# Moving the second layer's conditioning product from GpSimd to TensorE, and rebuilding the RMSNorms around token columns

## The chip, the cores and the metric

One core of one Trainium2 chip runs the whole program. The metric is the device time in microseconds; before the change it is 2354.69 us, the median of three runs (2350.09 to 2358.26).

## What is computed

Two layers run over 256 latent and 256 context tokens of width 1024, held feature-major as 8 rows of 128 features by 512 tokens. Each layer needs a conditioning vector of 6 x 1024 numbers for each of two streams, and each of its two sub-layers starts with a modulated RMSNorm.

```python
sc_x = jax.nn.silu(c); sc_c = jax.nn.silu(c_ctx)
for i in range(2):
    m = (sc_x @ ada_w[i] + ada_b[i])[:, None, :]      # ada_w[i]: 1024 x 6144, fp32
    mc = sc_c @ ada_w[i] + ada_b[i]
    # modulate(x, g, shift, scale) = rmsnorm(x, g) * (1 + scale) + shift
    # layer 0: h @ ab_w_in -> conv | attention -> @ ab_w_out, then SwiGLU (2816 wide)
    # layer 1: h @ ssd_w_in -> SSD scans -> @ ssd_w_out, then top-2-of-8 expert SwiGLU
    # every sub-layer: residual add of gate * y
# out = rmsnorm(x, final_g)
```

## The kernel before

Every large product is made of three fp32r matmuls per tile (high x high, high x low, low x high halves, L405 to L407): ScalarE writes the high half of each weight unit (L888), VectorE the low half (L1198), and the units follow each other in a two-deep ring. Layer 0's conditioning comes first: TensorE multiplies the 2-column condition with 12 chunks of 512 columns in plain fp32 (L435) and turns each result row into columns (L443). Layer 1's conditioning is done by GpSimd alongside layer 0's projections, in 24 chunks of 256 columns (L1104 to L1109); TensorE only sums its partitions (L462). A norm squares 8 rows on ScalarE, sums them with 8 fp32 matmuls by a matrix of ones, which also spread the sum over all partitions (L400), takes root and reciprocal of 128x512 values (L854, L1180), scales (L1187), modulates (L875), and splits each row in halves (L866, L1183; in the first norm L1252). The first norm's rows are modulated only after all 12 chunks, and a projection works through its first 128 output columns with all 8 rows before the second.

Of the kernel before, what the change touches and what calls it, by code (L numbers as in the profile page):

```python
# [17 lines left out]
F32 = mybir.dt.float32  # L18
# [32 lines left out]
ADA_SLOTS = 4  # L51
ADA_SLOT = 4096
UNIT = 2048
# [6 lines left out]
DOWN_ROWS = ((0, 8), (8, 15), (15, 22))  # L60
U_IN, U_OUT, U_GU, U_DOWN, U_DT, U_Z, U_XBC, U_SO, U_END = 0, 9, 13, 35, 47, 48, 56, 68, 76
# [14 lines left out]
for _name, _n in (("ident", 128), ("ones", 128), ("le", 128), ("ge", 128), ("lt", 128), ("gt", 128),  # L76
                  ("iota", 128), ("rot", 128)):
    CONST[_name] = (_c, _n)
    _c += _n
NCONST = _c  # L80
# [19 lines left out]
def build(nc, A, out):  # L100
    with ExitStack() as ctx:
# [35 lines left out]
        cond = take(KD, 2)  # L137
        MOD = take(2, 48, 2)
        GAIN = take(4, KD, 2)
        RSTD = take(T)  # L140
        ring_at = place["at"]
# [7 lines left out]
        ada_at = arena_n - ADA_SLOTS * ADA_SLOT  # L149
        ada_slot = [at(ada_at + s * ADA_SLOT, ADA_SLOT) for s in range(ADA_SLOTS)]  # L150

# [25 lines left out]
        ADAP = take(KD, 256)  # L177

        attention_end, place["at"] = place["at"], area
# [4 lines left out]
        ADAC = take(2, 256)  # L184
        assert attention_end <= place["at"] - 2 * UNIT
        assert ada_at >= hth_at + 4096
        ROW = at(area, 2, 512)
        assert area + 1024 <= ada_at
# [22 lines left out]
        CBM = take(2, 2, P)  # L211
# [33 lines left out]
        ready = [sem(f"ada_in{s}") for s in range(ADA_SLOTS)]  # L245
        raw_in = [sem(f"dense_in{s}") for s in range(2)]
        hi_done, lo_done, tile_done = sem("hi_done"), sem("lo_done"), sem("tile_done")
        adw_in, adc_ready, adc_folded = sem("adw_in"), sem("adc_ready"), sem("adc_folded")
        hh_ready = [sem(f"hh_ready{i}") for i in range(3)]
        hl_ready = [sem(f"hl_ready{i}") for i in range(3)]  # L250
# [3 lines left out]
        cond_ready, ada_done, mod_ready = sem("cond_ready"), sem("ada_done"), sem("mod_ready")  # L254
        sq_ready = [sem(f"sq_ready{i}") for i in range(5)]
        ss_ready = [sem(f"ss_ready{i}") for i in range(5)]
        ms_ready = [sem(f"ms_ready{i}") for i in range(5)]
        rms_ready = [sem(f"rms_ready{i}") for i in range(5)]
        hn_ready = [sem(f"hn_ready{i}") for i in range(5)]
        h_ready = [sem(f"h_ready{i}") for i in range(5)]  # L260
# [46 lines left out]

        @block.sync
        def _(sp):
            sp.dma_start(smalls, A["smalls"]).then_inc(small_in, 16)  # L310
            sp.dma_start(consts, A["consts"]).then_inc(small_in, 16)
            sp.dma_start(XT, A["xT"].rearrange("(k p) t -> p k t", p=P)).then_inc(x_in, 16)

# [13 lines left out]
            for c in range(12):  # L327
                if c >= ADA_SLOTS:
                    sp.wait_ge(ada_done, c - ADA_SLOTS + 1)
                v = ada_slot[c % ADA_SLOTS].rearrange("p (k n) -> p k n", k=KD)  # L330
                sp.dma_start(v, ada_w[0][:, :, 512 * c:512 * c + 512]).then_inc(ready[c % ADA_SLOTS], 16)
# [63 lines left out]
        def _(pe):  # L395
            def norm(i, n):

                for k in range(KD):
                    pe.wait_ge(sq_ready[i], k + 1)
                    last = pe.matmul(psum[:, 6, 0:n], ones, HT[:, k, 0:n], start=k == 0, stop=k == KD - 1)  # L400
                last.then_inc(ss_ready[i], 1)
# [7 lines left out]
            def project(n, slot, banks, width, free, xs=None, norm_i=None, rows=(0, KD), last_row=KD):  # L409
# [40 lines left out]
            for c in range(12):  # L450
# [35 lines left out]
            last.then_inc(tile_done, 1)  # L486

# [12 lines left out]
            for g in range(NKV):  # L500
# [32 lines left out]
                fold_sums(3 + g, 2)  # L533
# [3 lines left out]
            for i in range(4):  # L537
# [15 lines left out]
            pe.wait_ge(abo_added, 8)  # L553
# [5 lines left out]
            for j in range(4):  # L559
                for h, rows in enumerate(DOWN_ROWS):  # L560
# [3 lines left out]
                    if n % 2 == U_DOWN % 2:  # L564
                        fold_sums(18 + (n - U_DOWN) // 2, 1)
            norm(2, T)


# [5 lines left out]
            for b in range(TB):  # L574
                cols = slice(b * P, (b + 1) * P)
                for k in range(KD):
                    if b == 0:
                        pe.wait_ge(hl_ready[2], k + 1)
# [4 lines left out]
            pe.wait_ge(dn_added, 8)  # L583
# [141 lines left out]
            norm(3, L)  # L725


            for b in range(LB):
                for k in range(KD):
                    pe.wait_ge(h_ready[3], k + 1)  # L730
# [104 lines left out]
            norm(4, L)  # L835
# [3 lines left out]
        def _(act):  # L839
            steps = Tally(act, act_step)  # L840

            def ada_rows(slot, c, first=False):
                act.wait_ge(ada_done, c + 1)
                if not first:
                    act.wait_ge(ada_folded, c - 1)
                act.activation(ROW[0:2, slot % 2, :], psum[0:2, 4 + slot % 2, :], ACT.Copy).then_inc(ada_row, 1)

            def norm(i, n, ready_sem, value):

                for k in range(KD):  # L850
                    act.wait_ge(ready_sem, value(k))
                    act.activation(HT[:, k, 0:n], XT[:, k, 0:n], ACT.Square).then_inc(sq_ready[i], 1)
                act.wait_ge(ms_ready[i], 1)
                act.activation(RSTD[:, 0:n], RSTD[:, 0:n], ACT.Sqrt).then_inc(rms_ready[i], 1)  # L854
                if i == 0:
                    for c in range(12):
                        ada_rows(c, c, first=c < 2)
                    split(0, 0, first=True)
                    split(0, 1, first=True)
                layer, which = divmod(i, 2)  # L860
                if i < 4:
                    act.wait_ge(mod_ready, layer + 1)
                def high(k):

                    act.wait_ge(h_ready[i], k + 1)
                    act.activation(HTH[:, k, :], HT[:, k, :], ACT.Copy).then_inc(hh_ready[i], 1)  # L866

                for k in range(KD):
                    act.wait_ge(hn_ready[i], k + 1)
                    if i == 4:  # L870
                        act.activation(HT[:, k, 0:n], HT[:, k, 0:n], ACT.Copy, scale=small("final_g")[:, k:k + 1])\
                           .then_inc(out_ready, 1)
                        continue
# [3 lines left out]
                    last.then_inc(h_ready[i], 1)  # L877
                    if i < 3 and k:
                        high(k - 1)
                if i < 3:  # L880
                    high(KD - 1)

# [13 lines left out]
            act.activation(cond, small("c").rearrange("p (k s) -> p k s", s=2), ACT.Silu).then_inc(cond_ready, 1)  # L896
# [830 lines left out]
```

## Time and profile before

| what | value |
|---|---|
| timed runs | 2354.69 us median |
| span of the profiled execution | 2348.8 us |
| TensorE matmul busy | 2158.6 us (92%) |
| VectorE, ScalarE, GpSimd busy | 63%, 47%, 18% |
| chain that ended last, by engine | PE 85%, DVE 8%, ACT 3%, issue 2%, POOL 2% |
| PE busy in 740 to 750 us (gate and up projections) | 10.0 of 10 us, 48 matmul records, granted clock 1.00 |
| PE busy in 120 to 140 us (first norm's second half) | 8.70 of 20 us, granted clock 0.59 |
| PE busy in 420 to 430 us (second norm) | 2.52 of 10 us, granted clock 0.52 |

The span is that of the profiled execution, beside the timed median. A plain fp32 matmul leaves two records in the trace, an fp32r matmul leaves one. The clock is given as a share of full speed.

### The profile page before, as it was taken

To read this page: it belongs to the slowest core of one execution; us is meant where nothing else is said; L and a number is where in the kernel's file an instruction comes from. 1 tells how busy PE (TensorE), PEld (TensorE's weight loads), DVE (VectorE), ACT (ScalarE), POOL (GpSimd) and SP (SyncE) were. 2 spreads that over 40 slices of the span, in tenths; PEclk is the share of its full clock that TensorE was granted. 3 is DMA by queue.
4 is the path that set the end of the run, shared out by engine and by line. 5 is a ranking of instruction groups with operands and counts; after the bars stand their busy time and mean duration, and the time that the engine had idled before them with its cause. 6 is when DMAs were issued, how large, how long until landed. Compare 5 with 4: busy or idle time off the path is not lost.

```text
span 2348.8 us, 26740 instructions
## 1 busy us (share of the span) xinstructions
PE 2158.6 (92%) x9884; PEld 1689.7 (72%) x9884; DVE 1485.2 (63%) x1424; ACT 1111.4 (47%) x1076; POOL 423.0 (18%) x236
## 2 busy tenths in 40 slices
PE   7979789799989979987768799999999999999997
PEld 2258447588878769874448688888888888888885
DVE  1065674523323253566764697979888888889796
ACT  1132342423221243331123576767777777777674
POOL 0057226455445100016610000000000000000000
PEclk9989779899999969998978799999999999999999
DMA  9534102244434315220004599999999999999993
GB/s 334 180 108 139 54 19 90 84 130 143 138 125 136 106 37 161 86 94 18 0 1 147 179 374 330 371 350 354 370 330 370 330 369 331 369 333 370 332 367 119
DMA packets 248341, 486.20 MB, mean 207 GB/s; under 512 B 8272, under 2 KB 85200, under 8 KB 248272
## 3 DMA queue, kind: packets, MB, share of 16 engines
q1 hardware_dynamic: 241744, 460.09, 55.3%
q0 software_dynamic: 6528, 25.17, 3.2%
q8 instruction: 46, 0.75, 0.1%
q14 instruction: 23, 0.19, 0.0%
HBM read 484.18 MB, written 1.05 MB: 207 GB/s over the span
## 4 chain that ended last, share of the span: by engine, by line
PE 85%; DVE 8%; ACT 3%; issue 2%; POOL 2%; DMA 0%; DVEq 0%; SPq 0%; ACTq 0%
PE psum L405 23%; PE psum L406 23%; PE psum L407 23%; PE psum L435 4%; PE psum L400 1%; PE psum L759 1%; PE psum L818 1%; PE psum L774 1%; PE psum L529 1%; POOL buffer L1124 1%; PE psum L508 1%; ACT buffer L875 1%; ACT dense_hi L888 1%; DVE h_lo L1252 1%; PE psum L628 1%
## 5 line engine op out<-in xcount | busy, mean ns | idle before, releaser
L1592 DVE TENSOR_TENSOR weight_lo<-buffer,weight_hi 128x2048 fp32r<-128x2048 f32 x336 | 769.3, 2290 | 146.4 <-ACT weight_hi L1050 146.2
L1050 ACT ACTIVATE weight_hi<-buffer 128x2048 fp32r<-128x2048 f32 x336 | 644.5, 1919 | 259.3 <-PE psum L407 259.3
L1198 DVE TENSOR_TENSOR dense_lo<-buffer,dense_hi 128x2048 fp32r<-128x2048 f32 x76 | 196.2, 2582 | 505.4 <-ACT dense_hi L888 505.4
L405 PE MATMUL psum<-weight_hi,slots_hi 128*128 128x512 f32 x896 | 356.2, 397 | 0.7 <-ACT slots_lo L1056 0.7
L407 PE MATMUL psum<-weight_hi,slots_lo 128*128 128x512 f32 x896 | 350.2, 391 | 0.0
L406 PE MATMUL psum<-weight_lo,slots_hi 128*128 128x512 f32 x896 | 349.7, 390 | 0.0
L888 ACT ACTIVATE dense_hi<-buffer 128x2048 fp32r<-128x2048 f32 x76 | 145.3, 1913 | 427.7 <-PE psum L407 427.7
L405 PE MATMUL psum<-h_hi,dense_hi 128*128 128x512 f32 (+1 forms) x808 | 305.5, 378 | 32.6 <-DVE h_lo L1183 15.9
L406 PE MATMUL psum<-h_lo,dense_hi 128*128 128x512 f32 (+1 forms) x808 | 302.8, 375 | 0.0
L407 PE MATMUL psum<-h_hi,dense_lo 128*128 128x512 f32 (+1 forms) x808 | 300.8, 372 | 0.0
L405 PEld LDWEIGHTS psum<-h_hi,dense_hi 128*128 128x128 f32 x808 | 154.4, 191 | 66.3 <-issue 19.0
L407 PEld LDWEIGHTS psum<-weight_hi,slots_lo 128*128 128x128 f32 x896 | 168.7, 188 | 36.1
L405 PEld LDWEIGHTS psum<-weight_hi,slots_hi 128*128 128x128 f32 x896 | 168.9, 189 | 34.7 <-ACT slots_lo L1056 0.9
L406 PEld LDWEIGHTS psum<-weight_lo,slots_hi 128*128 128x128 f32 x896 | 169.0, 189 | 33.8
L405 PE MATMUL psum<-weight_hi,hidden_hi 128*128 128x512 f32 x448 | 176.8, 395 | 0.0
L406 PE MATMUL psum<-weight_lo,hidden_hi 128*128 128x512 f32 x448 | 175.3, 391 | 0.0
L407 PE MATMUL psum<-weight_hi,hidden_lo 128*128 128x512 f32 x448 | 174.9, 390 | 0.0
L407 PEld LDWEIGHTS psum<-h_hi,dense_lo 128*128 128x128 f32 x808 | 154.5, 191 | 27.6
L406 PEld LDWEIGHTS psum<-h_lo,dense_hi 128*128 128x128 f32 x808 | 154.5, 191 | 24.7
L1106 POOL TENSOR_TENSOR buffer<-buffer 128x1024 f32<-128x1024 f32 x64 | 159.0, 2485 | 5.0
L1104 POOL TENSOR_TENSOR buffer<-buffer,buffer 128x2048 f32<-128x2048 f32 x32 | 119.4, 3730 | 125.6 <-DMA buffer<-ada_w 125.0
L407 PEld LDWEIGHTS psum<-weight_hi,hidden_lo 128*128 128x128 f32 x448 | 84.1, 188 | 19.3
(242 smaller groups left out, 2750.4 us busy)
## 6 DMA issues: line engine op xcount, KB each, us to landing
buffer<-moe_w_gate SPq DMA_DIRECT2D x112, 1024.0 KB, 5.2
buffer<-moe_w_up SPq DMA_DIRECT2D x112, 1024.0 KB, 5.3
buffer<-moe_w_down SPq DMA_DIRECT2D x112, 1024.0 KB, 5.1
buffer<-ada_w SPq DMA_DIRECT2D x12, 2048.0 KB, 8.6
buffer<-ada_w POOLq DMA_DIRECT2D x24, 1024.0 KB, 5.9
buffer<-ssd_w_in SPq DMA_DIRECT2D x20, 1024.0 KB, 5.4
buffer<-ffn_w_gate SPq DMA_DIRECT2D x11, 1024.0 KB, 5.4
buffer<-ffn_w_up SPq DMA_DIRECT2D x11, 1024.0 KB, 6.2
```

The source lines that it names most:

```text
L400: last = pe.matmul(psum[:, 6, 0:n], ones, HT[:, k, 0:n], start=k == 0, stop=k == KD - 1)
L405: pe.matmul(dst, wh, xh, start=start, stop=False)
L406: pe.matmul(dst, wh, xl, start=False, stop=False)
L407: return pe.matmul(dst, wl, xh, start=False, stop=stop)
L435: last = pe.matmul(psum[0:2, bank, :], cond[:, k, :], wide(slot)[:, k, :], start=k == 0, stop=k == KD - 1)
L508: pe.matmul(psum[:, 4 + s % 2, k0:T], Q[lo:lo + HD, 2 * g + hh // 2, qb * P:(qb + 1) * P], KK[lo:lo + HD, g, k0:T], start=True, stop=True) ...
L888: act.activation(DWH[r][:].rearrange("p k n -> p (k n)"), DRAW[r], ACT.Copy).then_inc(hi_done, 1)
L1050: act.activation(WH[u % PAIRS][:], raw[u % RAWS], ACT.Copy).then_inc(m_hi, 1)
L1104: steps.step(pool.tensor_tensor(prod, ADAW, cond[:, :, s_:s_ + 1].broadcast_to([P, KD, 256]), ALU.mult))
L1106: steps.step(pool.tensor_tensor(prod[:, 0:n, :], prod[:, 0:n, :], prod[:, n:2 * n, :], ALU.add))
L1198: dve.tensor_tensor(DWL[r][:].rearrange(flat), DRAW[r], DWH[r][:].rearrange(flat).bitcast(F32), ALU.subtract).then_inc(lo_done, 1)
L1592: dve.tensor_tensor(WL[u % PAIRS][:], raw[u % RAWS], WH[u % PAIRS][:].bitcast(F32), ALU.subtract)\
```

## The change

Layer 1's conditioning product goes to TensorE: 24 chunks of 256 columns, each 8 fp32 matmuls after one unit of the gate and up projections (two after the first down units), with the row copied out by ScalarE and turned into columns by 2 small matmuls; GpSimd only issues the loads. Both conditions are held in 32 columns, 2 of them filled. Of layer 0's 12 chunks, 4 stay ahead of the first projection and 8 follow the first eight projections. The norm's sums use the squares as the stationary operand and one moving column of ones, so that a block of 128 tokens gives one column; root and reciprocal act on 4 columns, and a diagonal matrix and 4 matmuls of 128 columns spread them again. Sums of rows already finished run between the units of the output projection. The first unit behind norms 0 and 1 takes both output halves row by row.

```diff
-        cond = take(KD, 2)
+        cond = take(KD, 32)
         MOD = take(2, 48, 2)
         GAIN = take(4, KD, 2)
         RSTD = take(T)
+        RS4 = take(8)
...
         @block.sync
         def _(sp):
             sp.dma_start(smalls, A["smalls"]).then_inc(small_in, 16)
             sp.dma_start(consts, A["consts"]).then_inc(small_in, 16)
-            sp.dma_start(XT, A["xT"].rearrange("(k p) t -> p k t", p=P)).then_inc(x_in, 16)
...
+            def ada_load(c):
+
+                slot = ada_place(c)
+                if c >= ADA_FIRST:
+                    sp.wait_ge(ada_done, c - 3 if c < 7 else c - 2)
+                v = ada_slot[slot].rearrange("p (k n) -> p k n", k=KD)
+                sp.dma_start(v, ada_w[0][:, :, 512 * c:512 * c + 512]).then_inc(ready[slot], 16)
+
+            ada_load(0)
+            sp.dma_start(XT, A["xT"].rearrange("(k p) t -> p k t", p=P)).then_inc(x_in, 16)
+            for c in range(1, ADA_FIRST):
+                ada_load(c)
 
             starts = [2 * CONV_CH, 2 * CONV_CH + 256, CONV_CH, CONV_CH + 256, 0, 256,
                       3 * CONV_CH, 3 * CONV_CH + 256, 3 * CONV_CH + 512]
             for n, c0 in enumerate(starts):
                 load(n, n % 2, rows(ab_in, c0), first=n < 2)
+                if 1 <= n:
+                    ada_load(ADA_FIRST + n - 1)
             sp.dma_start(ropec, A["rope"]).then_inc(rope_in, 16)
             for i in range(4):
                 load(U_OUT + i, (U_OUT + i) % 2, rows(ab_out, 256 * i))
@@ -393,12 +409,31 @@
...
-            def norm(i, n):
-
-                for k in range(KD):
-                    pe.wait_ge(sq_ready[i], k + 1)
-                    last = pe.matmul(psum[:, 6, 0:n], ones, HT[:, k, 0:n], start=k == 0, stop=k == KD - 1)
-                last.then_inc(ss_ready[i], 1)
+            def sums(i, n, ks):
+
+                for k in ks:
+                    pe.wait_ge(sq_ready, 8 * i + k + 1)
+                    for b in range(n // P):
+                        last = pe.matmul(stats(b), HT[:, k, b * P:(b + 1) * P], ones[:, 0:1],
+                                         start=k == 0, stop=k == KD - 1)
+                    if k == KD - 1:
+                        last.then_inc(ss_ready, 1)
+
+            def first_sums():
+
+                pe.wait_ge(sq_ready, KD)
+                for b in range(TB):
+                    for k in range(KD):
+                        last = pe.matmul(psum[:, 6, b:b + 1], HT[:, k, b * P:(b + 1) * P], ones[:, 0:1],
+                                         start=k == 0, stop=k == KD - 1)
+                last.then_inc(ss_ready, 1)
+
+            def spread_rms(i, n):
+
+                for b in range(n // P):
+                    pe.wait_ge(diag_ready, BLOCKS[i] + b + 1)
+                    pe.matmul(psum[:, 6, b * P:(b + 1) * P], ones, DG[:, b, :], start=True, stop=True)\
+                      .then_inc(rb_ready, 1)
 
             def product(dst, wh, wl, xh, xl, start, stop):
 
@@ -416,60 +451,89 @@
                         pe.wait_ge(*free[t])
                     for k in range(*rows):
                         if norm_i is not None and t == 0:
-                            pe.wait_ge(hl_ready[norm_i], k + 1)
+                            pe.wait_ge(hl_ready, 8 * norm_i + k + 1)
                         kk = k - rows[0]
...
-            def wide(slot):
-                return ada_slot[slot].rearrange("p (k n) -> p k n", k=KD)
-
-            def ada_chunk(slot, c, first=False):
-
-                bank = 4 + slot % 2
-                if not first:
+            def strips(bank, n, w):
+
+                for k in range(KD):
+                    last = pe.matmul(psum[0:32, bank, 0:n], cond[:, k, :], w[:, k, :], start=k == 0, stop=k == KD - 1)
+                return last
+
+            def ada_chunk(c):
+
+                pe.wait_ge(ready[ada_place(c)], 16 * ada_turn(c))
+                if c >= 2:
                     pe.wait_ge(ada_row, c - 1)
-                for k in range(KD):
-                    last = pe.matmul(psum[0:2, bank, :], cond[:, k, :], wide(slot)[:, k, :],
-                                     start=k == 0, stop=k == KD - 1)
-                last.then_inc(ada_done, 1)
-
-            def ada_fold(slot, c):
+                strips(4 + c % 2, 512, ada_slot[ada_place(c)].rearrange("p (k n) -> p k n", k=KD)).then_inc(ada_done, 1)
+
+            def ada_fold(c):
 
                 pe.wait_ge(ada_row, c + 1)
                 for t in range(4):
-                    last = pe.matmul(psum[:, 7, bass.ds((4 * c + t) * 2, 2)], ROW[0:2, slot % 2, t * P:(t + 1) * P],
-                                     ident[0:2, 0:2], start=True, stop=True)
+                    last = pe.matmul(psum[:, 7, (4 * c + t) * 2:(4 * c + t) * 2 + 2], ROW[0:32, c % 2, t * P:(t + 1) * P],
+                                     const("sel")[0:32], start=True, stop=True)
                 last.then_inc(ada_folded, 1)
 
+            def ada1_chunk(c):
+
+                pe.wait_ge(adw_in, 16 * c + 16)
+                strips(4, 256, ADAW).then_inc(ada1_done, 1)
+
+            def ada1_fold(c):
+
+                pe.wait_ge(ada1_row, c + 1)
+                for t in range(2):
+                    last = pe.matmul(psum[:, 7, bass.ds(96 + 4 * c + 2 * t, 2)], ROW1[0:32, t * P:(t + 1) * P],
+                                     const("sel")[0:32], start=True, stop=True)
+                last.then_inc(ada1_folded, 1)
+
+            def by_rows(n, slot, banks, width, norm_i, free):
+
+
+                pe.wait_ge(lo_done, n + 1)
+                for t in range(2):
+                    if free[t] is not None:
+                        pe.wait_ge(*free[t])
+                for k in range(KD):
+                    pe.wait_ge(hl_ready, 8 * norm_i + k + 1)
+                    for t in range(2):
+                        last = product(psum[:, banks[t], 0:width], DWH[slot][:, k, t * P:(t + 1) * P],
+                                       DWL[slot][:, k, t * P:(t + 1) * P], HTH[:, k, 0:width], HTL[:, k, 0:width],
+                                       k == 0, k == KD - 1)
+                        if k == KD - 1:
+                            last.then_inc(tile_done, 1)
...
             pe.wait_ge(small_in, 32)
-            norm(0, T)
             pe.wait_ge(cond_ready, 1)
-            for c in range(12):
-                pe.wait_ge(ready[c % ADA_SLOTS], 16 * (c // ADA_SLOTS + 1))
-                ada_chunk(c % 4, c, first=c < 2)
-                if c:
-                    ada_fold(c - 1, c - 1)
-            ada_fold(11, 11)
-
-            def fold_sums(c, streams):
-
-                pe.wait_ge(adc_ready, c + 1)
-                for t in range(2):
-                    for st_ in range(streams):
-                        last = pe.matmul(psum[:, 7, bass.ds((48 + 2 * c + t) * 2 + st_, 1)],
-                                         ADAC[:, st_, t * P:(t + 1) * P], ones[:, 0:1], start=True, stop=True)
-                last.then_inc(adc_folded, 1)
+            ada_chunk(0)
+            ada_chunk(1)
+            first_sums()
+            ada_fold(0)
+            spread_rms(0, T)
+            ada_chunk(2)
+            ada_fold(1)
+            ada_chunk(3)
+            ada_fold(2)
+            ada_fold(3)
 
 
             for n in range(8):
                 done = (None, ha_done, gc_done, gb_done)[n // 2]
                 free = [done and (done, 2 * (n % 2) + t + 1) for t in range(2)]
-                project(n, n % 2, [2 * (n % 2), 2 * (n % 2) + 1], T, free, norm_i=0 if n == 0 else None)
-                if n in (2, 4, 6):
-                    fold_sums(n // 2 - 1, 2)
+                if n == 0:
+                    by_rows(0, 0, (0, 1), T, 0, free)
+                else:
+                    project(n, n % 2, [2 * (n % 2), 2 * (n % 2) + 1], T, free)
+                if n:
+                    if n == 1:
+                        pe.wait_ge(mod_ready, 1)
+                    ada_fold(ADA_FIRST + n - 1)
+                ada_chunk(ADA_FIRST + n)
 
             pe.wait_ge(lo_done, 9)
             pe.wait_ge(qkv_done, 1)
@@ -484,6 +548,7 @@
                     last = product(psum[:, 1, cols], HTH[:, k, cols], HTL[:, k, cols], DWH[0][:, k, P:2 * P],
                                    DWL[0][:, k, P:2 * P], k == 0, k == KD - 1)
             last.then_inc(tile_done, 1)
+            ada_fold(11)
...
                 project(n, n % 2, [(2 * n) % 4, (2 * n) % 4 + 1], T, free, xs=(CATH, CATL))
-                if i in (1, 3):
-                    fold_sums(5 + i // 2, 2)
-            norm(1, T)
+                if i:
+                    sums(1, T, range(2 * i - 2, 2 * i))
+            sums(1, T, range(6, 8))
+            spread_rms(1, T)
 
 
             def gate_up(i, first=False):
                 for w in range(2):
                     done = (gate_done, f_ready)[w]
                     free = [None if first else (done, 2 * i + t - 1) for t in range(2)]
-                    project(U_GU + 2 * i + w, 1 - w, ((2, 3), (0, 1))[w], T, free, norm_i=1 if first and w == 0 else None)
-                fold_sums(7 + i, 2 if first else 1)
-
-            pe.wait_ge(abo_added, 8)
+                    banks = ((2, 3), (0, 1))[w]
+                    if first and w == 0:
+                        by_rows(U_GU, 1, banks, T, 1, free)
+                    else:
+                        project(U_GU + 2 * i + w, 1 - w, banks, T, free)
+                    if not first or w:
+                        ada1_fold(2 * i + w - 1)
+                    ada1_chunk(2 * i + w)
+
             gate_up(0, first=True)
             with pe.Fori(1, 11) as i:
                 gate_up(i)
@@ -561,9 +631,16 @@
                     n = U_DOWN + 3 * j + h
                     free = [(dn_added, 2 * (j - 2) + t + 1) if h == 0 and j >= 2 else None for t in range(2)]
                     project(n, n % 2, (2 * (j % 2), 2 * (j % 2) + 1), T, free, xs=(ATH, ATL), rows=rows, last_row=NF)
-                    if n % 2 == U_DOWN % 2:
-                        fold_sums(18 + (n - U_DOWN) // 2, 1)
...
+                        if n - U_DOWN < 2:
+                            ada1_chunk(22 + n - U_DOWN)
+                if j == 1:
+                    pe.wait_ge(mod_ready, 3)
+                if j:
+                    sums(2, T, range(2 * j - 2, 2 * j))
+            sums(2, T, range(6, 8))
+            spread_rms(2, T)
...
+                if j:
+                    sums(3, L, range(2 * j - 2, 2 * j))
+            sums(3, L, range(6, 8))
+            spread_rms(3, L)
...
+            def ada1_rows(c):
+
+                act.wait_ge(ada1_done, c + 1)
+                if not isinstance(c, int) or c:
+                    act.wait_ge(ada1_folded, c)
+                act.activation(ROW1[0:32, :], psum[0:32, 4, 0:256], ACT.Copy).then_inc(ada1_row, 1)
+
+            def square(i, n, ready_sem, value, k):
+
+                act.wait_ge(ready_sem, value)
+                act.activation(HT[:, k, 0:n], XT[:, k, 0:n], ACT.Square).then_inc(sq_ready, 1)
+
+            def root(i, n):
+
+                act.wait_ge(ss_ready, i + 1)
+                src = psum[:, 4:4 + n // P, STAT] if i else psum[:, 6, 0:TB]
+                act.activation(RS4[:, 0:n // P], src, ACT.Sqrt, scale=1.0 / D,
+                               bias=const("eps")).then_inc(rms_ready, 1)
...
+            ada_rows(0)
+            for k in range(KD):
+                square(0, T, x_in, 16, k)
+            ada_rows(1)
+            root(0, T)
+            ada_rows(2)
+            ada_rows(3)
+            modulated(0, T, {2: lambda: split(0, 0, first=True), 6: lambda: split(0, 1, first=True)})
...
-            for n in range(U_OUT, U_GU):
-                ahead(n)
-            norm(1, T, abo_added, lambda k: k + 1)
+            for i in range(4):
+                if i < 3:
+                    ahead(U_OUT + i)
+                for k in range(2 * i, 2 * i + 2):
+                    square(1, T, abo_added, k + 1, k)
+            root(1, T)
+            ahead(U_GU - 1)
+            modulated(1, T)
...
+                ada1_rows(2 * i)
                 split(i + U_GU // 2 + 2, 0)
                 for t in range(2):
                     act.wait_ge(f_ready, 2 * i + t + 1)
                     act.activation(ATH[:, 2 * i + t, :], GS[:, t, :], ACT.Copy).then_inc(fh_done, 1)
+                ada1_rows(2 * i + 1)
...
-            steps = Tally(pool, pool_step)
-
-            def fetch(c):
+            pool.memset(cond, 0.0).then_inc(cond_zero, 1)
+            pool.wait_ge(abo_added, 8)
+            for c in range(24):
+                if c:
+                    pool.wait_ge(ada1_done, c)
                 pool.dma_start(ADAW, ada_w[1][:, :, c * 256:(c + 1) * 256]).then_inc(adw_in, 16)
-
-            pool.wait_ge(cond_ready, 1)
-            pool.wait_ge(ada_done, 12)
-            fetch(0)
-            for c in range(24):
-                pool.wait_ge(adw_in, 16 * (c + 1))
-                for s_ in ((1, 0) if c < 8 else (0,)):
-                    prod = (ADAW, ADAP)[s_]
-                    steps.step(pool.tensor_tensor(prod, ADAW, cond[:, :, s_:s_ + 1].broadcast_to([P, KD, 256]), ALU.mult))
-                    for n in (4, 2):
-                        steps.step(pool.tensor_tensor(prod[:, 0:n, :], prod[:, 0:n, :], prod[:, n:2 * n, :], ALU.add))
-                    if c and (s_ == 1 or c >= 8):
-                        pool.wait_ge(adc_folded, c)
-                    last = pool.tensor_tensor(ADAC[:, s_, :], prod[:, 0, :], prod[:, 1, :], ALU.add)
-                    if s_ == 1:
-                        steps.step(last)
-                last.then_inc(adc_ready, 1)
-                pool.wait_ge(adc_ready, c + 1)
-                if c < 23:
-                    fetch(c + 1)
...
-            def norm(i, n):
-                dve.wait_ge(ss_ready[i], 1)
-                rs = RSTD[:, 0:n]
-                dve.tensor_scalar(rs, psum[:, 6, 0:n], 1.0 / D, EPS, ALU.mult, ALU.add).then_inc(ms_ready[i], 1)
-                dve.wait_ge(rms_ready[i], 1)
-                st.step(dve.reciprocal(rs, rs))
+            def norm(i, n, after=None):
+
+                dve.wait_ge(rms_ready, i + 1)
+                st.step(dve.reciprocal(RS4[:, 0:n // P], RS4[:, 0:n // P]))
+                for b in range(n // P):
+                    dve.tensor_scalar(DG[:, b, :], ident, RS4[:, b:b + 1], None, ALU.mult).then_inc(diag_ready, 1)
+
                 def low(k):
-                    dve.wait_ge(hh_ready[i], k + 1)
+                    dve.wait_ge(hh_ready, 8 * i + k + 1)
                     dve.tensor_tensor(HTL[:, k, :], HT[:, k, :], HTH[:, k, :].bitcast(F32), ALU.subtract)\
-                       .then_inc(hl_ready[i], 1)
-
+                       .then_inc(hl_ready, 1)
+
+                dve.wait_ge(rb_ready, BLOCKS[i] + n // P)
                 for k in range(KD):
-                    dve.tensor_tensor(HT[:, k, 0:n], XT[:, k, 0:n], rs, ALU.mult).then_inc(hn_ready[i], 1)
-                    if i in (1, 2) and k >= 2:
+                    dve.tensor_tensor(HT[:, k, 0:n], psum[:, 6, 0:n], XT[:, k, 0:n], ALU.mult).then_inc(hn_ready, 1)
+                    if i < 3 and k >= 2:
                         low(k - 2)
-                if i in (1, 2):
+                    if after and k in after:
+                        after[k]()
+                if i < 3:
                     low(KD - 2)
                     low(KD - 1)
...
+                    if k == 2:
+                        st.step(modulation(1, 0, 16, 2, (ada1_folded, 24), (0,)))
+                        modulation(1, 16, 48, 1, (ada1_folded, 24), (1,)).then_inc(mod_ready, 1)
```

## Rows read from the trace of the kernel before

**Rows 1.** Chain of waits, start of the program: start us, duration us, what.
```profile
36.81 6.96 PE psum L435 x16
43.77 0.98 PE psum L443 x8
```

**Rows 2.** Instructions by line and form, 0 to 900 us: count, busy us, mean ns, idle before.
```profile
L462 PE MATMUL psum<-buffer,buffer 128*128 128x1 f32 x128 | 15.8, 236 | 0.0
```

**Rows 3.** Chain of waits, second norm, last output projection to first gate projection.
```profile
408.48 0.24 PE psum L407
...
411.29 7.15 PE psum L400 x16
...
419.84 3.36 DVE buffer L1180
...
429.65 3.80 DVE h_lo L1183
...
442.43 0.50 PE psum L405
```

More of the change, by code:

```diff
@@ L176, in build @@
         att_s = take(8, 8)
-        ADAP = take(KD, 256)
-        attention_end, place["at"] = place["at"], area
+        ROW = take(2, 512)
+        assert place["at"] <= arena_n - ADA_SLOT
+        ada_at = [arena_n - ADA_SLOT, area + 4096, area + 8192, area + 14024]
+        ada_slot = [at(o, ADA_SLOT) for o in ada_at]
+        place["at"] = area
         ATH, ATL = take_r("ff_hi", NF, T), take_r("ff_lo", NF, T)
@@ L183, in build @@
         ADAW = take(KD, 256)
[L184 to L188, printed above, removed]
+        ROW1 = take(256)
+        assert place["at"] <= arena_n
         place["at"] = area
@@ L210, in build @@
         SW = take(6, SH)
-        CBM = take(2, 2, P)
+        CBM = RSTD.rearrange("p (a b c) -> p a b c", a=2, b=2)
         S = HT.rearrange("p a b -> p (a b)")[:, 0:2048].rearrange("p (a b) -> p a b", a=4)
@@ L253, in build @@
         ada_row, ada_folded = sem("ada_row"), sem("ada_folded")
[L254 to L260, printed above, removed]
+        cond_zero, cond_ready, ada_done, mod_ready = (sem(n) for n in ("cond_zero", "cond_ready", "ada_done", "mod_ready"))
+        sq_ready, ss_ready, rms_ready, diag_ready, rb_ready = (
+            sem(n) for n in ("sq_ready", "ss_ready", "rms_ready", "diag_ready", "rb_ready"))
+        hn_ready, h_ready, hh_ready, hl_ready = (sem(n) for n in ("hn_ready", "h_ready", "hh_ready", "hl_ready"))
         dve_step, act_step, pool_step = sem("dve_step"), sem("act_step"), sem("pool_step")
@@ L834, in _ @@
                 scatter(2 * NE - 1)
-            norm(4, L)
+            sums(4, L, range(KD))
+            spread_rms(4, L)
         @block.scalar
@@ L840, in _, with ada_rows @@
             steps = Tally(act, act_step)
-            def ada_rows(slot, c, first=False):
+            def ada_rows(c):
                 act.wait_ge(ada_done, c + 1)
-                if not first:
+                if c >= 2:
                     act.wait_ge(ada_folded, c - 1)
-                act.activation(ROW[0:2, slot % 2, :], psum[0:2, 4 + slot % 2, :], ACT.Copy).then_inc(ada_row, 1)
-            def norm(i, n, ready_sem, value):
-                for k in range(KD):
[L851 to L873, printed above, removed]
@@ new lines, in root, with modulated, high @@
+            def root(i, n):
[3 more added lines that the diff above has]
+                               bias=const("eps")).then_inc(rms_ready, 1)
+            def modulated(i, n, after=None):
+                layer, which = divmod(i, 2)
+                act.wait_ge(mod_ready, (1, 2, 3, 3)[i])
+                def high(k):
+                    act.wait_ge(h_ready, 8 * i + k + 1)
+                    act.activation(HTH[:, k, :], HT[:, k, :], ACT.Copy).then_inc(hh_ready, 1)
+                for k in range(KD):
+                    act.wait_ge(hn_ready, 8 * i + k + 1)
@@ L876, in norm, with output @@
                                               scale=GAIN[:, i, k, s:s + 1], bias=MOD[:, layer, 24 * which + k, s:s + 1])
-                    last.then_inc(h_ready[i], 1)
+                    last.then_inc(h_ready, 1)
                     if i < 3 and k:
                         high(k - 1)
+                    if after and k in after:
+                        after[k]()
                 if i < 3:
                     high(KD - 1)
+            def output():
+                for k in range(KD):
+                    act.wait_ge(hn_ready, 32 + k + 1)
+                    act.activation(HT[:, k, 0:L], HT[:, k, 0:L], ACT.Copy, scale=small("final_g")[:, k:k + 1])\
+                       .then_inc(out_ready, 1)
             def split(q, r, first=False):
@@ L895, in _ @@
             act.wait_ge(small_in, 32)
-            act.activation(cond, small("c").rearrange("p (k s) -> p k s", s=2), ACT.Silu).then_inc(cond_ready, 1)
-            norm(0, T, x_in, lambda k: 16)
+            act.wait_ge(cond_zero, 1)
+            act.activation(cond[:, :, 0:2], small("c").rearrange("p (k s) -> p k s", s=2), ACT.Silu).then_inc(cond_ready, 1)
+            ada_rows(0)
+            for k in range(KD):
+                square(0, T, x_in, 16, k)
[4 more added lines that the diff above has]
+            modulated(0, T, {2: lambda: split(0, 0, first=True), 6: lambda: split(0, 1, first=True)})
             for n in range(9):
@@ L913, in _ @@
                         ahead(n)
+                if n < 8:
+                    ada_rows(ADA_FIRST + n)
             for t in range(4):
@@ L960, in _ @@
                 gate(i)
-            for n in range(U_DOWN, U_DT):
-                ahead(n)
-            norm(2, T, dn_added, lambda k: k + 1)
+            for j in range(4):
+                for h in range(3):
+                    if j < 3 or h < 2:
+                        ahead(U_DOWN + 3 * j + h)
+                    if j == 0 and h < 2:
+                        ada1_rows(22 + h)
+                for k in range(2 * j, 2 * j + 2):
+                    square(2, T, dn_added, k + 1, k)
+            root(2, T)
+            ahead(U_DT - 1)
+            modulated(2, T)
             act.activation(NEGA, small("a_log"), ACT.Exp).then_inc(dt_exp, 1)
@@ L1027, in _ @@
                 act.activation(YNH[:, t, :], ZS[:, t, :], ACT.Copy).then_inc(yh_ready, 1)
-            for n in range(U_SO, U_END):
-                ahead(n)
-            norm(3, L, so_added, lambda k: k + 1)
+            for j in range(4):
+                for h in range(2):
+                    ahead(U_SO + 2 * j + h)
+                for k in range(2 * j, 2 * j + 2):
+                    square(3, L, so_added, k + 1, k)
+            root(3, L)
+            modulated(3, L)
             for n in range(4):
@@ L1204, in ahead, with modulation @@
                     split((n + 2) // 2, n % 2)
-            def modulation(layer):
-                wide_ = 48 if layer == 0 else 16
-                if layer == 0:
-                    dve.wait_ge(ada_folded, 12)
-                else:
-                    dve.wait_ge(adc_folded, 24)
+            def modulation(layer, lo, hi, streams, done, parts):
+                dve.wait_ge(*done)
                 raw_ = psum[:, 7, 96 * layer:96 * layer + 96].rearrange("p (t s) -> p t s", s=2)
                 bias = small("ada_b")[:, 48 * layer:48 * layer + 48].unsqueeze(2)
-                st.inc(dve.tensor_tensor(MOD[:, layer, :, 0:1], raw_[:, :, 0:1], bias, ALU.add))
-                st.step(dve.tensor_tensor(MOD[:, layer, 0:wide_, 1:2], raw_[:, 0:wide_, 1:2], bias[:, 0:wide_, :], ALU.add))
-                for which in range(2):
+                last = dve.tensor_tensor(MOD[:, layer, lo:hi, 0:streams], raw_[:, lo:hi, 0:streams],
+                                         bias[:, lo:hi, :].broadcast_to([P, hi - lo, streams]), ALU.add)
+                for which in parts:
+                    st.step(last)
                     i = 2 * layer + which
@@ L1222, in modulation @@
                                                     1.0, gain.unsqueeze(2).broadcast_to([P, KD, ns]), ALU.add, ALU.mult)
-                    if which == 0:
-                        st.inc(last)
-                last.then_inc(mod_ready, 1)
-                dve.wait_ge(mod_ready, layer + 1)
+                return last
             def residual(layer, which, k, src, streams):
@@ L1246, in _, with early @@
             dve.wait_ge(x_in, 16)
-            norm(0, T)
-            split(0, 0)
-            modulation(0)
-            for k in range(KD):
-                dve.wait_ge(hh_ready[0], k + 1)
-                dve.tensor_tensor(HTL[:, k, :], HT[:, k, :], HTH[:, k, :].bitcast(F32), ALU.subtract)\
-                   .then_inc(hl_ready[0], 1)
-            split(0, 1)
+            def early():
+                modulation(0, 0, 16, 2, (ada_folded, 4), (0,)).then_inc(mod_ready, 1)
+            norm(0, T, {0: early, 4: lambda: split(0, 0), 7: lambda: split(0, 1)})
             for n in range(9):
@@ L1327, in _ @@
             st.n = steps0 + per_g * NKV
+            dve.wait_ge(mod_ready, 2)
             for k in range(KD):
-                if k % 2 == 1:
-                    ahead(U_OUT + k // 2)
                 dve.wait_ge(tile_done, 2 * U_OUT + k + 1)
                 residual(0, 0, k, psum[:, (2 * U_OUT + k) % 4, :], 2).then_inc(abo_added, 1)
-            norm(1, T)
+                if k % 2 and k < 7:
+                    ahead(U_OUT + k // 2)
+            norm(1, T, {3: lambda: ahead(U_GU - 1)})
             def gated_up(i):
```

56 lines of the change are left out of this document (31 added, 25 removed).

## The prediction

> TensorE bounds the kernel where most of the change acts: through the gate and up projections it has no idle time at full clock, so every matmul added there lengthens the end.
>
> Added: a layer 0 chunk of 8 matmuls by 512 columns takes 6.96 us, and turning it 0.98 us [rows 1]. A layer 1 chunk has half the columns and half the turning, an estimate of 3.97 us; 24 of them make 95 us. The partition sums that go away are 64 matmuls, two records each, for 15.8 us [rows 2]. Net 79 us slower, all on the path. Layer 0's 12 chunks only change place.
>
> Removed: in the second norm TensorE's useful work stops from 408.7 to 442.4 us, 33.7 us [rows 3]. The 7.15 us of sums shrink to the last rows' few (about 2 us; the other 6 us run earlier, still on TensorE), the 3.36 us reciprocal nearly vanishes, and only one row must be split before TensorE starts. I take VectorE's 3.80 us on the low halves to be lengthened by GpSimd computing beside it, which ends too. I expect about 16 us of idle with the moved sums, so 18 us gained. The third norm, without GpSimd beside it, should gain 12 us with a shorter stretch at half clock; the fourth and the last, half as wide, 4 us each. Attention loses GpSimd's disturbance of VectorE, about 10 us. At the start the later loads and 8 us of small sums nearly eat what the row-by-row projection gives: 3 us gained. Together 51 us.
>
> Sum: 2355 + 79 - 51 = 2383 us.
>
> The strongest way to the other side: GpSimd's interference and the half-clock stretches behind each norm cost more than I count, 30 us in attention and 20 us at each of the three wide norms, which would give about 2345 us.
>
> Predicted 2383 us, range 2364 to 2404. Chances: faster by over 0.3% 0.08, within 0.3% 0.06, slower by over 0.3% 0.86.

## The result and the profile after

The kernel became slower: 2423.95 us median (2413.73 to 2426.35, four runs) against 2352.39 us for the kernel before beside it, a ratio of 1.0282 with a 95% interval of 1.0247 to 1.0317. The forecast was 2383 us with a range up to 2404 us, so the direction was right and the time lies above the range. The profiled execution has a span of 2424.5 us, 75.7 us more than the profiled one before.

The page of the kernel after, with the rows that answer to the table of before:

```profile
span 2424.5 us, 27797 instructions
PE 2273.6 (94%) x10444; PEld 1759.0 (73%) x10444; DVE 1415.6 (58%) x1435; ACT 1117.9 (46%) x1100; POOL 115.7 (5%) x109
PE 88%; DVE 6%; ACT 2%; issue 1%; POOL 1%; DMA 1%; DVEq 0%; SPq 0%; ACTq 0%
L464 PE MATMUL psum<-buffer,buffer 128*32 128x256 f32 (+1 forms) x576 | 176.4, 460 | 13.1 <-DMA buffer<-ada_w 13.1
```

GpSimd fell from 18% to 5% and TensorE's busy time rose by 115 us. L464 is the conditioning product of both layers: 384 of its 576 records (two a matmul) are layer 1's 24 chunks of 8 matmuls, the other 192 layer 0's.

In the table of the profile before, the row for 740 to 750 us stands for the gate and up projections; by the trace those run from 427.5 to 685.2 us, and 740 to 750 us lies in the down projections. The reading itself holds: from 500 to 600 us TensorE is busy 100.0 of 100 us at a granted clock of 1.00, before and after.

The chain of waits in the gate and up projections after the change (start us, duration us, what; most of the 48 products between the chunks are left out):

```profile
446.25 0.53 PE psum L491 x4
446.79 3.57 PE psum L464 x16
450.36 0.43 PE psum L440
...
461.65 0.53 PE psum L491 x4
```

From 446.25 to 461.65 us is one unit: 15.4 us. In the kernel before, GpSimd's partition sums come once every two units:

```profile
483.42 0.34 PE psum L462 x4
...
505.84 0.34 PE psum L462 x4
```

Two units with their sums took 22.4 us, 11.2 us each. The unit grew by 4.2 us, and nothing in it waits. [rows 1] gave 3.48 us for half a layer 0 chunk, where 3.57 us came; [rows 2] is the group that is gone.

The chain of waits at the second norm after the change, which answers to [rows 3]:

```profile
406.19 3.80 PE psum L417 x32
...
410.01 0.27 ACT buffer L945
...
410.31 0.19 DVE buffer L1287
...
410.52 0.30 DVE buffer L1289
...
410.87 2.09 PE psum L435 x8
...
416.39 0.70 DVE h_lo L1293
...
417.23 0.76 PE psum L440
```

The sums behind the stage fell from 7.15 to 3.80 us, the reciprocal from 3.36 to 0.19 us, and the spreading (L435) is a new 2.09 us. The low half of a row takes 0.69 us at each of its eight turns. Before, the first two took 0.69 us as well, the third 3.80 and the fourth 1.75 us. The third began while GpSimd was multiplying, and TensorE had by then begun its products. From the timeline of the kernel before (start us, duration us, what, idle time ahead of it):

```profile
427.48 0.77 PE L405 MATMUL psum<-h_hi,dense_hi 128*128 128x512 f32 x1 [9.06 <-DVE h_lo L1183]
...
428.81 4.10 POOL L1104 TENSOR_TENSOR buffer<-buffer,buffer 128x2048 f32<-128x2048 f32 x1 [4.96 <-DMA buffer<-ada_w]
...
429.65 3.80 DVE L1183 TENSOR_TENSOR h_lo<-buffer,h_hi 128x512 fp32r<-128x512 f32 x1 [0.21 <-ACT h_hi L866]
...
433.51 0.50 PE L405 MATMUL psum<-h_hi,dense_hi 128*128 128x512 f32 x1 [2.97 <-DVE h_lo L1183]
```

The stages by the first and last matmul of each in the traces, us, of the kernel before, the one after, and the experiments below (each column is one profiled execution):

| stretch | before | after | one matmul of eight | no chunks | GpSimd again | place put back | before, shifted |
|---|---|---|---|---|---|---|---|
| start to the end of the first projections | 244.8 | 245.2 | 243.4 | 245.2 | 243.3 | 245.1 | 245.2 |
| attention | 117.6 | 113.5 | 108.2 | 108.2 | 150.9 | 107.5 | 127.2 |
| output projection | 46.3 | 47.5 | 47.5 | 47.5 | 44.8 | 47.4 | 44.8 |
| gap at the second norm | 18.8 | 11.0 | 10.6 | 10.6 | 17.6 | 10.9 | 23.4 |
| gate and up, to the first down matmul | 264.3 | 344.5 | 282.1 | 253.7 | 266.1 | 342.0 | 263.6 |
| down | 125.4 | 133.1 | 129.6 | 125.0 | 125.8 | 133.0 | 125.8 |
| third norm to the last SSD input matmul | 232.5 | 228.6 | 231.8 | 227.7 | 235.7 | 232.2 | 235.6 |
| SSD scans, to the first output matmul | 191.0 | 188.2 | 191.2 | 200.9 | 187.4 | 197.5 | 199.0 |
| SSD output and fourth norm | 86.0 | 85.1 | 85.0 | 85.1 | 85.1 | 85.1 | 85.9 |
| experts and last norm | 1022.1 | 1027.8 | 1027.9 | 1028.1 | 1028.0 | 1024.1 | 1025.2 |

The gate and up stage and the down stage lengthened by 80.2 and 7.7 us. The start, where eight chunks moved behind the first projection, gained nothing: 244.8 against 245.2 us. Attention is the same code in the kernel after and in the three kernels made from it without GpSimd work; it took 113.5 us after at a mean granted clock of 0.74, and 107.5 to 108.2 us in the other three at 0.79. Before, it took 117.6 us at 0.78.

### The profile page after: what moved, and what is told of

It is laid out like the page before. It is cut to its first block, busy times and chain, and to the rows that moved or that the text cites. A ratio compares the mean times of both kernels' runs of the same rounds, so it can differ in the third digit from the quotient of the medians.

```text
span 2424.5 us, 27797 instructions
## 1 busy us (share of the span) xinstructions
PE 2273.6 (94%) x10444; PEld 1759.0 (73%) x10444; DVE 1415.6 (58%) x1435; ACT 1117.9 (46%) x1100; POOL 115.7 (5%) x109
## 4 chain that ended last, share of the span: by engine, by line
PE 88%; DVE 6%; ACT 2%; issue 1%; POOL 1%; DMA 1%; DVEq 0%; SPq 0%; ACTq 0%
PE psum L440 23%; PE psum L441 23%; PE psum L442 23%; PE psum L464 7%; PE psum L838 1%; PE psum L897 1%; PE psum L594 1%; PE psum L573 1%; PE psum L853 1%; PE psum L417 1%; DMA buffer<-ada_w 1%; PE psum L582 1%; PE psum L704 1%; PE psum L729 1%; POOL buffer L1233 1%
## 5 line engine op out<-in xcount | busy, mean ns | idle before, releaser
L1311 DVE TENSOR_TENSOR dense_lo<-buffer,dense_hi 128x2048 fp32r<-128x2048 f32 x76 | 174.1, 2292 | 473.7 <-ACT dense_hi L983 473.7
L440 PE MATMUL psum<-h_hi,dense_hi 128*128 128x512 f32 (+1 forms) x808 | 308.0, 381 | 17.6 <-DVE dense_lo L1311 13.3
L464 PE MATMUL psum<-buffer,buffer 128*32 128x256 f32 (+1 forms) x576 | 176.4, 460 | 13.1 <-DMA buffer<-ada_w 13.1
L464 PEld LDWEIGHTS psum<-buffer,buffer 128*32 128x32 f32 x576 | 61.1, 111 | 108.3 <-issue 70.1
```

Of the source, the lines that this page charges most:

```text
L440: pe.matmul(dst, wh, xh, start=start, stop=False)
L464: last = pe.matmul(psum[0:32, bank, 0:n], cond[:, k, :], w[:, k, :], start=k == 0, stop=k == KD - 1)
L1311: dve.tensor_tensor(DWL[r][:].rearrange(flat), DRAW[r], DWH[r][:].rearrange(flat).bitcast(F32), ALU.subtract).then_inc(lo_done, 1)
```

## Experiment 1: one matmul of each chunk's eight

```diff
             def ada1_chunk(c):
                 pe.wait_ge(adw_in, 16 * c + 16)
-                strips(4, 256, ADAW).then_inc(ada1_done, 1)
+                pe.matmul(psum[0:32, 4, 0:256], cond[:, 0, :], ADAW[:, 0, :], start=True, stop=True).then_inc(ada1_done, 1)
```

> Leaves out seven of the eight matmuls of each of layer 1's 24 conditioning chunks; loads, row copies, turning and order stay. Theory A (the chunks' own TensorE time is the cost): in the trace after the change 8 of them take 3.57 us, so 24 x 7 x 0.446 = 75 us go, to about 2349 us. Rival B (the time is lost in the new order of the first stage and in waits the chunks bring, and the matmuls themselves mostly fill idle time): less than 40 us go, so it stays above 2384 us.

Measured: 2353.83 us median (2351.21 to 2360.63) against 2354.08 us before, ratio 1.0001 (0.9989 to 1.0013). Some 70 us went with 168 matmuls, 0.42 us each, where theory A had 75 us; rival B is out. The chain of waits of this run, one unit:

```profile
448.23 0.53 PE psum L491 x4
448.76 0.55 PE psum L485 x2
449.31 0.43 PE psum L440
...
460.70 0.53 PE psum L491 x4
```

A unit takes 12.5 us here and 15.4 us with eight matmuls: (15.4 - 12.5) / 7 = 0.42 us for each.

## Experiment 2: no layer 1 product at all

```diff
-                    if not first or w:
-                        ada1_fold(2 * i + w - 1)
-                    ada1_chunk(2 * i + w)
...
-                    if n - U_DOWN < 3:
-                        ada1_fold(21 + n - U_DOWN)
-                        if n - U_DOWN < 2:
-                            ada1_chunk(22 + n - U_DOWN)
...
-                ada1_rows(2 * i)
...
-                last = dve.tensor_tensor(MOD[:, layer, lo:hi, 0:streams], raw_[:, lo:hi, 0:streams],
+                last = dve.tensor_tensor(MOD[:, layer, lo:hi, 0:streams],
+                                         raw_[:, lo:hi, 0:streams] if done else bias[:, lo:hi, :].broadcast_to([P, hi - lo, streams]),
```

> Leaves out layer 1's conditioning product altogether on TensorE (all 8 matmuls of each chunk, the row copy and the 2 turning matmuls; the modulation is made from the bias alone); the loads of its weights stay. Theory A, with the 4.5 us by which a projection unit grew in the trace: 24 x 4.5 = 109 us go, to about 2315 us; what it loses beyond the run with one matmul of eight, some 34 us or 1.4 us a chunk, is one matmul, the turning and the change between kinds of matmul. Rival B: still above 2384 us. If chunks cost only what I forecast for them, 3.97 us, 95 us go, to about 2329 us.

Measured: 2323.64 us median (2317.39 to 2335.0), ratio 0.9856 (0.9833 to 0.9879). The product costs 2424.0 - 2323.6 = 100.4 us, 4.2 us a chunk, between my two figures of 95 and 109 us. The run lies 30.5 us under the kernel before; since the 64 partition sums (15.8 us) are gone in it too, all the rest of the change, the norms, the row-by-row units, the new order and the idle GpSimd, is worth 14.7 us. These are differences of medians; the interval of the ratio puts the kernel between 2315 and 2326 us, the product's cost between 98 and 109 us, and the rest between 13 and 23 us. The profiled execution took 2334.2 us, one of the two longest of the six: its SSD scans took 200.9 us at a mean granted clock of 0.79, against 191.0 us at 0.84 before.

## Experiment 3: layer 1's product on GpSimd again

```diff
+            def fold_sums(c, streams):
+                pe.wait_ge(adc_ready, c + 1)
+                for t in range(2):
+                    for st_ in range(streams):
+                        last = pe.matmul(psum[:, 7, bass.ds((48 + 2 * c + t) * 2 + st_, 1)],
+                                         ADAC[st_][:, t * P:(t + 1) * P], ones[:, 0:1], start=True, stop=True)
+                last.then_inc(adc_folded, 1)
...
-                if i:
-                    sums(1, T, range(2 * i - 2, 2 * i))
-            sums(1, T, range(6, 8))
+                if i in (1, 3):
+                    fold_sums(4 + i // 2, 2)
+            sums(1, T, range(8))
...
-            pool.wait_ge(abo_added, 8)
+            pool.wait_ge(cond_ready, 1)
+            pool.wait_ge(ada_done, 12)
+            fetch(0)
...
+                    steps.step(pool.tensor_tensor(prod, ADAW, cond[:, :, s_:s_ + 1].broadcast_to([P, KD, 256]), ALU.mult))
```

> Undoes one part alone: layer 1's product is on GpSimd again, from the end of layer 0's chunks on, with TensorE summing its partitions (64 small matmuls); the norms, the row-by-row units and the order of layer 0's chunks stay as after the change; the sums of norms 1 and 2 run in one piece behind their stage. Theory A (moving the product is the whole loss, the rest gains): 2424 - 109 + 14 for the partition sums + about 5 for GpSimd disturbing VectorE again = about 2334 us, some 20 us faster than the kernel before. Rival C (the relief from GpSimd is what gains, the rest gives nothing): about 2350 us or more, no faster than before.

Measured: 2388.25 us median (2385.73 to 2399.58), ratio 1.0161 (1.0127 to 1.0196). Theory A missed by 54 us. Rival C had about 2350 us or more, and the time lies 38 us above its figure. The table of stages says where: attention took 150.9 us. GpSimd starts its chunks only at 228 us in this kernel, so its first chunks, those for both streams, fall into attention. The groups by line, form and engine over attention, of this kernel:

```profile
L1216 POOL TENSOR_TENSOR buffer<-buffer,buffer 128x2048 f32<-128x2048 f32 x8 | 29.1, 3633 | 20.5 <-DMA buffer<-ada_w 20.1
...
L1429 DVE TENSOR_SCALAR buffer<-buffer,buffer 128x512 f32<-128x512 f32 x16 | 18.0, 1122 | 0.6
```

the same softmax scaling on VectorE in the kernel before, where GpSimd is mostly waiting in attention:

```profile
L1321 DVE TENSOR_SCALAR buffer<-buffer,buffer 128x512 f32<-128x512 f32 x16 | 10.1, 631 | 0.6
```

and in experiment 2, where GpSimd computes nothing there:

```profile
L1418 DVE TENSOR_SCALAR buffer<-buffer,buffer 128x512 f32<-128x512 f32 x16 | 7.8, 486 | 0.6
```

One operation takes 486, 631 or 1122 ns on average with 0, 26 or 69 us of GpSimd work in the stretch. The waits of TensorE in attention of experiment 3, and under them those of the kernel before (what waited, on what: us in total, times, longest):

```profile
PE psum L580 <- DVE buffer L1429: 28.1, 10, 5.5
```

```profile
PE psum L517 <- DVE buffer L1321: 12.9, 11, 4.8
```

So this kernel isn't a clean removal of one part. Outside attention it takes 2384.6 - 150.9 = 2233.7 us, the kernel before 2348.8 - 117.6 = 2231.2 us: with GpSimd computing again, the new norms and orders together gained nothing there. Two things of this kernel work against them: it runs all 32 matmuls of the second norm's sums in one piece behind the stage (9.56 us, and so the gap of 17.6 us is partly the edit's own), and it has the change's place of HT, told next, which costs some us (6 to 8 us by the stages). So the run doesn't show that the new norms are worth nothing.

## Experiments 4 and 5: where HT begins

In every kernel with the change so far the expert stage, whose code it doesn't touch, is 6 us longer. The change adds 8 words to the constants, so HT and the buffers that share its place (the halves h_lo, the experts' hidden_hi) begin 32 bytes off a multiple of 64. Experiment 4 is the kernel after, put back on one; experiment 5 the kernel before, put off it.

```diff
-NCONST = -(-_c // 8) * 8
+NCONST = -(-_c // 16) * 16
...
-        RS4 = take(8)
+        RS4 = take(16)
```

> The kernel after the change with 8 words of padding more in the constants and 8 in the small reciprocal buffer, so that HT and what shares its place (h_lo, the experts' hidden_hi) begin at a multiple of 64 bytes again, as in the kernel before; nothing else differs. Theory D (matmuls that read operands there are slower since the change moved them by 32 bytes): the gate projections' fp32r matmuls come back from one every 0.232 us towards 0.229, the expert stage with the end goes from 1027.8 to about 1022 us, the whole about 9 us shorter, 2415 us. Rival E (the extra time there is something else, such as a run's state or the removed GpSimd work): expert stage stays at 1028 us and the whole at 2424 us.

Measured: 2425.27 us (2416.03 to 2429.87), ratio 1.0292 (1.0238 to 1.0347): no gain in the whole, where 2415 us were expected.

```diff
+        place["at"] += 8
         ht_at = place["at"]
...
+        place["at"] += 8
         ring_at = place["at"]
```

> The kernel before the change with 8 words of padding ahead of HT and 8 behind RSTD, so that HT, h_lo and the experts' hidden_hi begin 32 bytes off a multiple of 64 while the weights' ring stays on one; nothing else differs. Theory D: gate matmuls go from one every 0.2288 us to 0.231, the expert stage with the end from 1022 to about 1028 us, the whole about 9 us longer, 2363 us. Rival E: no difference, 2354 us.

Measured: 2371.01 us (2356.4 to 2385.28), ratio 1.0065 (1.0034 to 1.0095); 2363 us were expected.

The rate follows the place in both directions. The groups of one and the same expert matmul over 1450 to 2300 us, of the kernel before, after, experiment 4 and experiment 5 (mean ns is the last number before the second bar):

```profile
L406 PE MATMUL psum<-weight_lo,hidden_hi 128*128 128x512 f32 x356 | 139.3, 391 | 0.0
```

```profile
L441 PE MATMUL psum<-weight_lo,hidden_hi 128*128 128x512 f32 x392 | 155.6, 397 | 0.0
```

```profile
L441 PE MATMUL psum<-weight_lo,hidden_hi 128*128 128x512 f32 x392 | 153.4, 391 | 0.0
```

```profile
L408 PE MATMUL psum<-weight_lo,hidden_hi 128*128 128x512 f32 x368 | 144.6, 393 | 0.0
```

In the gate and up projections the starts of consecutive fp32r matmuls lie 0.229 us apart before and 0.231 in experiment 5, 0.232 after and 0.230 in experiment 4. The 168 matmuls behind each expert's hidden values took 39.3 us before, 40.0 after, 39.3 in experiment 4 and 39.7 in experiment 5. So putting the place back returns the whole loss of these matmuls, and by the table of stages 3.7 us in the expert stage and 2.5 us in gate and up. Shifting the kernel before brings about half of the loss of these matmuls, 3.1 us in the expert stage; what makes the other half is open.

In the whole it drowns. In the profiled execution of experiment 4 attention was 6.0 us shorter than after, the third norm's stretch 3.6 us longer, and the SSD scans took 197.5 us at a mean granted clock of 0.82 against 188.2 us at 0.85. The 17 us of experiment 5 are more than the place gives, mostly attention (127.2 us at 0.68, against 117.6 us at 0.78) and the scans (199.0 us); why the clock was lower there stays open.

## Why the prediction was right in direction and wrong in size

**What made the kernel slower.** Layer 1's conditioning product was put on TensorE where TensorE had no idle time. With that product left out of the changed kernel, and all else kept, the time was 2323.6 us against 2424.0 us with it: the product costs 100 us, and the kernel before takes 2354.1 us. With one of the eight matmuls of each chunk left in, the time was 2353.8 us. Before, GpSimd did this work beside the projections and TensorE paid 15.8 us for summing partitions. The net loss of the move is 85 us, and the rest, the new norms and orders together with an idle GpSimd, gives back 15 us of it (13 to 23 us by the run's interval): 2354 + 85 - 15 = 2424.

**That TensorE bounds the gate and up stage, so that each added matmul lengthens the end: right.** It was busy 100.0 of 100 us from 500 to 600 us, and a unit with its chunk went from 11.2 to 15.4 us with no wait in it.

**The cost of the product, forecast 95 us less 16 us of sums, so 79 us: nearly right.** It was 100 less 16 us, 85 us. The eight matmuls of 256 fp32 columns took 3.57 us (forecast 3.48), the turning into columns 0.53 us (0.49), and the rest of a chunk, some 0.1 us, goes with the change from one kind of matmul to the other. A price read from the same operation in the same kernel at twice the size was off by 5%.

**The gains, forecast 51 us: wrong; they are 15 us.** This is the step that failed, and it makes 36 of the 41 us of error. Most of it is the second, third, fourth and last norm, forecast at 38 us together. The terms below are read from one profiled execution of each kernel, so each is uncertain by some us (attention and the third norm show how much):

- Second norm, forecast 18 us. The prediction took the 33.7 us between the last output matmul and the point where the chain of waits comes back to TensorE as time without useful work. TensorE had already run 18 product matmuls in it, from 427.5 to 441.9 us, because the kernel before also takes its first gate unit row by row, for the first half of the output columns. The gap ahead of the first product was 18.8 us and became 11.0 us. From the start of the output projection to the first down matmul the kernel before takes 46.3 + 18.8 + 264.3 = 329.4 us, the changed kernel without chunks 47.5 + 10.6 + 253.7 = 311.8 us: 17.6 us less, of which the 32 dropped partition sums there are some 8 us. So about 10 us belong to the norm, the row order and the idle GpSimd. That GpSimd had lengthened VectorE's 3.80 us was right: the same operation took 0.69 us twice just before it, the long one began 0.84 us after a GpSimd multiply of 4.10 us and ended 0.54 us after it, and TensorE then waited 2.97 us for it. The Trainium skill, page SBUF — State Buffer, section Terms, calls the pair of ports that VectorE and GpSimd share exclusive, held for the full instruction. The trace agrees, by this one operation of 3.80 us.
- Third norm, forecast 12 us: 232.5 us became 227.7 us without chunks, but 231.8 us with one matmul of each chunk and 232.2 us with the full chunks and HT's place put back. The narrow projection behind it still runs at a granted clock of half speed (0.50 before, at 840 to 860 us, and 0.50 after, at 906 to 926 us), so the shorter gap didn't bring the stretch at half clock away. Between 0 and 5 us.
- Fourth and last norm, forecast 8 us: 37.2 us between the SSD output and the first expert product became 34.5 us, but the SSD output projection, into which sums moved, grew from 48.8 to 50.6 us, and the tail from the last expert matmul went from 24.1 to 24.0 us. About 1 us. The reciprocal of 1.76 us in the last norm went, but 16 small sums took 5.78 us where 8 wide ones took 5.28 us.
- Attention without GpSimd, forecast 10 us: about right. 117.6 us became 113.5 us in the changed kernel, at a mean granted clock of 0.74 against 0.78, but 107.5 to 108.2 us at 0.79 in the three kernels made from it without GpSimd work in attention. That is 9 to 10 us less, 2 of them two dropped groups of sums. VectorE's scaling of a softmax row took 486 ns with GpSimd idle, 631 ns before with 26 us of GpSimd work in the stretch, and 1122 ns with 69 us of it, when the product was given back to GpSimd at a time at which it fell into attention; attention then took 150.9 us.
- Start, forecast 3 us: nothing. The first projection began at 73.0 us in place of 126.2 us, but eight chunks of 7 us follow, and ahead of it TensorE has 10 us of small sums and 10.9 us of waiting for the first weights' low half.
- Not forecast at all: 32 bytes. The change's eight extra constant words moved HT, the buffer of the normed rows, and fp32r matmuls that read buffers at its place became 1 to 2% slower. With the place put back, these rates came back, the expert stage went from 1027.8 to 1024.1 us and gate and up became 2.5 us shorter. In the medians this didn't show: 2425.3 us against 2424.0 us.

How the 15 us divide between the idle GpSimd and the new norms is not shown. Attention and the two waits behind GpSimd's work in the second norm (2.97 and 3.27 us) suggest that the larger part is GpSimd's silence.

**The strongest way to the other side, 2345 us by large relief from GpSimd (30 us in attention, 20 us at each of three wide norms): did not come.** The relief in attention was 9 to 10 us, because GpSimd worked for only 26 of the 117 us there: it waits for TensorE to take each chunk's sum. The second norm gave about 10 us and the third at most 5. Its sum also leaves out the 8 us counted for the fourth and last norm; with them it would have been 2336 us.

## What to carry to other kernels

A product that an otherwise idle engine does slowly can be nearly free until something waits for it, here 15.8 us of partition sums on TensorE and a slower VectorE beside it; moved to the engine that bounds the stage it costs its full time, here 100 us for 24 chunks. Price the added side from the same operation in the trace, and the gained side only from gaps in the bounding engine's own instructions, not from pieces of the chain, which can jump over work that ran inside them. To price relief from a neighbour engine, first look how long that engine really computes in the stretch.

## What the runs showed of the hardware that was not expected

- fp32r matmuls of 512 columns were 1 to 2% apart by where HT begins. In the kernel before, one came every 0.229 us with the buffer at a multiple of 64 bytes and every 0.231 us with it 32 bytes off; after the change it was 0.232 us off the multiple and 0.230 us with the place put back. The same expert matmul took 391 ns mean before, 397 ns after, 391 ns with the place put back and 393 ns in the kernel before when shifted.
- A VectorE operation of 128x512 elements with both operands in SBUF took 486, 631 and 1122 ns on average as GpSimd's work in the stretch rose from 0 to 26 to 69 us. A subtraction of the same size, for the low half of a row, took 3.80 us against 0.69 us elsewhere when it began while a GpSimd multiply was running.
- Stages of equal code vary with the mean granted clock: attention without GpSimd work took 113.5 us at 0.74 and 107.5 to 108.2 us at 0.79, and the SSD scans took 187.4 us at 0.86 and 200.9 us at 0.79. Why the clock differs is not shown. A difference below that in the whole has to be read from stages.
